# A hybrid attention and SSM layer on eight cores: denominators, squares and heads at other places in program order, last pairs through memory side by side, shorter stops

## Chip, cores and metric

The kernel runs on the eight cores of one Trainium2 chip. Each core computes a quarter (2,048 positions) of one of the two sequences, with no exchange between cores; each reads what it needs of the earlier positions itself. The metric is the device time of one launch on the slowest core, in microseconds, as a median of runs.

## What is computed

```
h = x                                         # (2, 8192, 1024) float32, one layer
q, k, v, u = split(rms_norm(h) @ W_in + b_in) # 8 q heads, 2 kv heads of 64; u has 512 columns
attn = sliding window of 128 with sinks: softmax over 128-token blocks (this block and the one before),
       denom = sum(exp(s - m)) + exp(sink - m)
ssm  = GELU(S5 scan of u over the whole sequence + D * u); ssm = ssm * sigmoid(ssm @ w_glu + b_glu)
h = h + concat(rms_norm(attn), rms_norm(ssm)) @ W_out
h = h + (silu(gate) * value) @ W_down         # gate, value: causal depthwise conv(3) of rms_norm(h) @ W_up
out = rms_norm(h)
```

## The kernel before

The program is written by hand for each engine, with semaphores; the order of the first stage comes from one list, `order()` (PLAN), which every engine's function walks and from which each takes its own work. A core goes through these stages.

**Stage A** runs over 64 tiles of 128 tokens (i = 0 to 63). For each tile ScalarE squares the input (`square`, L811: sum of squares, logarithm, exponential, giving rstd), TensorE projects it on the 512 SSM columns (`project_u`, L546), VectorE takes the product out (`u_out`, L1057). Tiles from 32 on come a second time in a layout by channel, are cast by GpSimd (L1474, `xcb`) and are scaled by rstd only in `u_out`. The square of tile t waits for `u_out` of tile t - 3, the load of a tile waits for the square three tiles before, and a load of the channel layout stands behind it on SP's queue. Eight tiles make a window, after which TensorE turns `ub` in four blocks; ScalarE (`z_act`) and VectorE (`z_vec`, L1244) take turns in copying them to Zp and Zo.

From i = NA = 40 on the attention of 17 blocks of 128 queries runs beside this (n = i - 40). One step n has, in the list's order: "early" (exponentials of block n - 1 on ScalarE, L833; copies of the turned weights of n - 2, L1231, and `heads` of n - 3 on VectorE, L1111 and L1114; scaling of the heads of n - 4, L1464, and the denominators of n - 2, L1470, on GpSimd), "u", "tile" (square, cast of xcb), "scores" (TensorE, four PSUM banks, each behind two exponentials of the block before), "weight" (n < 12: SSM input weights, X1 on VectorE L1216, X2 and xb on GpSimd L1484 and L1489), "max" (VectorE L1095 and negm L1100, then GpSimd's esk L1479), the z blocks, turned SSM weights (TensorE L635, ScalarE L868), "late" (statistics and the qT copy L883 on ScalarE, behind TensorE's `turn_att` L619). VectorE's reciprocal (L1104) is the first thing of its step. Each engine does its own work strictly in this order. Steps n = 17 to 23 have no scores; the last tiles of `u` and the last blocks end there. Turned blocks, weights and heads share two PSUM banks in turn (`tp_bank`), so each waits for the copy two before. `project_u` uses banks 6 and 7 until tile 40, then bank 6 alone; bank 7 holds the heads.

At a stop every engine waits for the last event of every semaphore in a list (PH_A with 49 names, PH_C with 31).

**Stage C**: the SSM scan over 16 pairs of groups, q = 0 to 15, in four rounds. VectorE rotates and scans (L1306 to L1336), ScalarE applies GELU in place (L934). The result must change its layout, through memory: SP writes it to `gs` and reads it back to `yrow` (rounds 0 to 2) or, pair by pair, to `z3` (round 3; L1613, L1616). ScalarE casts it to `ybq` (`by_tokens`, L1536); the last eighth is cast in two halves by ScalarE (L918) and VectorE (L1356). ScalarE also casts the gate and output weights, 10 pieces of 512 KB (`gate_weights`), in three buffers: piece i is loaded when piece i - 3 is cast.

**Stage D**: 20 GLU products (L718) in five chunks of four, sigmoid (L953), product (L1368), square (L960), sums of squares by GpSimd (L1507) and by TensorE with a column of ones (L728) in bank 2, from which VectorE copies each chunk (L1373, srow). Then the output projection (L746) and the second norm. **Stage E**: the feed-forward part, L771 and L797.

## Time and profile before

| | us |
|---|---|
| median of 3 runs | 1243.46 (1243.27 to 1294.27) |
| the profiled execution | 1244.94 |
| its span on the slowest core (core 4) | 1243.1 |
| spans of the eight cores | 1233.5 to 1243.1 |
| PE, DVE, ACT, POOL busy | 973.3, 838.8, 637.3, 407.9 |
| first and last maximum of the attention (L1095) | 235.7, 393.4 |
| first GLU product (L718) | 647.0 |

In the profile PE is TensorE's matmul, PEld its weight loads, DVE VectorE, ACT ScalarE, POOL GpSimd, SPq SyncE's queue, which issues nearly all transfers. A row of the timeline has start and duration in us, then the engine, the line and the operation, output<-inputs by the program's names, and in brackets how long the engine was idle ahead of it and what released it; "issue" means that the engine's own instruction stream was the cause. PEclk is the mean granted TensorE clock as a share of full speed, and a share between a half and one is a mix of the two levels.

### The profile page before, as it was taken

The numbers are of one execution on the slowest core, as the hardware profiler recorded it, in microseconds if no ns is written. First come the engines' busy times: TensorE is split into PE (matmuls) and PEld (weight loads), VectorE is DVE, ScalarE is ACT, GpSimd is POOL, SyncE is SP. The second block draws the span as 40 slices with busy tenths as digits, with TensorE's granted clock in tenths as the row PEclk, the third lists the DMA queues.
The fourth block names the chain that finished last, engine by engine and source line by source line (L and its number), as shares of the span: only waits on it lengthen the run. The fifth ranks groups of instructions, "written<-read, shape, count | busy, mean of one in ns | idle before, by whom it ended". The sixth has DMA issues, their size and how long they took to land.

```text
span 1243.1 us, 20071 instructions; the slowest of 8 cores (1233.5 to 1243.1 us)
## 1 busy us (share of the span) xinstructions
PE 973.3 (78%) x5728; PEld 506.4 (41%) x5728; DVE 838.8 (67%) x1346; ACT 637.3 (51%) x1287; POOL 407.9 (33%) x344
## 2 busy tenths in 40 slices
PE   3799989778786633334227898999999999999997
PEld 1455434344443321122112444555555555544443
DVE  3575758867766379899926499788888888722232
ACT  4786412467676353656245255666666666611111
POOL 0513535657642310000008100456555655500000
PEclk9999999689898765556558799999999999999999
DMA  8953244433333303321860165332233223233232
GB/s 243 312 173 125 86 152 151 138 103 103 103 120 119 102 1 53 68 54 15 206 200 3 53 238 201 141 114 103 102 131 125 103 102 116 81 109 120 102 102 102
DMA packets 51019, 148.38 MB, mean 119 GB/s; under 512 B 14344, under 2 KB 18824, under 8 KB 47696
## 3 DMA queue, kind: packets, MB, share of 16 engines
q1 hardware_dynamic: 50176, 144.74, 36.3%
q0 software_dynamic: 736, 2.36, 0.7%
q8 instruction: 49, 0.80, 0.3%
q14 instruction: 58, 0.48, 0.1%
HBM read 124.45 MB, written 20.99 MB: 117 GB/s over the span
## 4 chain that ended last, share of the span: by engine, by line
PE 58%; DVE 18%; issue 10%; DMA 5%; ACT 5%; POOL 1%; DVEq 1%; SPq 1%; ACTq 0%; POOLq 0%
PE psum L771 25%; PE psum L797 12%; PE psum L546 6%; PE psum L579 4%; PE psum L746 3%; DMA xt<-xw 3%; DVE mx L1095 2%; ACT hnb L811 2%; PE psum L602 1%; DMA gs<-Zp 1%; PE psum L593 1%; PE psum L590 1%; PE psum L718 1%; DVE xr L1392 1%; DVE wv L1323 1%
## 5 line engine op out<-in xcount | busy, mean ns | idle before, releaser
L771 PE MATMUL psum<-hn2T,wub 128*128 128x412 bf16 (+1 forms) x1760 | 308.3, 338 | 1.3 <-ACT hn2T L984 1.3
L771 PEld LDWEIGHTS psum<-hn2T,wub 128*128 128x128 bf16 x1760 | 172.1, 98 | 136.8 <-issue 3.3
L1418 DVE SCALAR_TENSOR_TENSOR accv<-psum,cw_s,accv 128x410 f32<-128x410 f32 (+1 forms) x220 | 140.7, 640 | 53.4 <-ACT accv L1002 53.4
L1531 POOL TENSOR_TENSOR actT<-accg,accv 128x410 bf16<-128x410 f32 (+1 forms) x110 | 116.4, 1058 | 126.0 <-ACT accg L1007 119.6
L797 PE MATMUL psum<-wdb,actT 128*128 128x512 bf16 x704 | 152.1, 379 | 0.0
L1418 DVE SCALAR_TENSOR_TENSOR accg<-psum,cw_s,accg 128x410 f32<-128x410 f32 (+1 forms) x220 | 139.6, 634 | 3.8 <-ACT accg L1002 3.8
L811 ACT ACTIVATE hnb<-xt 128x1024 bf16<-128x1024 f32 x64 | 67.5, 1055 | 130.8 <-DVE ub L1057 105.7
L1002 ACT ACTIVATE accv<-psum,cb_s,cw_s 128x410 f32<-128x410 f32 (+1 forms) x110 | 76.1, 692 | 76.2 <-PE psum L771 74.1
L797 PEld LDWEIGHTS psum<-wdb,actT 128*128 128x128 bf16 x704 | 68.9, 98 | 82.9
L1002 ACT ACTIVATE accg<-psum,cb_s,cw_s 128x410 f32<-128x410 f32 (+1 forms) x110 | 76.1, 692 | 30.0 <-PE psum L771 29.3
L579 PE MATMUL psum<-hnT,winq 128*128 128x512 bf16 (+2 forms) x440 | 87.6, 355 | 2.5 <-DVE tA L1075 2.5
L1503 POOL CAST mixS<-gs 128x408 bf16<-128x408 f32 (+1 forms) x20 | 19.0, 963 | 209.6 <-DVE gs L1368 209.6
L546 PE MATMUL psum<-winu,xcb 128*128 128x512 bf16 x256 | 75.9, 450 | 10.6 <-DVE ub L1057 7.7
L1020 ACT ACTIVATE osq<-ob 128x1024 bf16<-128x1024 f32 x16 | 16.9, 1057 | 125.8 <-DVE ob L1435 125.8
L1435 DVE TENSOR_TENSOR ob<-psum,hr 128x512 f32<-128x512 f32 x32 | 22.1, 692 | 76.7 <-PE psum L797 74.3
L1513 POOL CAST wub<-wus 128x2048 bf16<-128x2048 f32 x22 | 41.6, 1890 | 97.6 <-DMA wus<-wup 97.3
L546 PE MATMUL psum<-winu,hnT 128*128 128x512 bf16 x256 | 63.3, 392 | 12.2 <-ACT hnT L825 11.0
L1457 POOL TENSOR_TENSOR qT<-tA,tB 128x512 bf16<-128x512 f32 (+1 forms) x20 | 44.6, 2266 | 66.7 <-DVE tB L1075 66.7
L833 ACT ACTIVATE pbf<-psum,negm 128x256 bf16<-128x256 f32 x136 | 62.2, 486 | 7.8 <-DVE negm L1100 6.9
L1007 ACT ACTIVATE accg<-accg 128x410 f32<-128x410 f32 (+1 forms) x110 | 58.7, 534 | 1.0 <-DVE accg L1418 1.0
L579 PEld LDWEIGHTS psum<-hnT,winq 128*128 128x128 bf16 x440 | 40.5, 99 | 44.3 <-issue 5.1
L546 PEld LDWEIGHTS psum<-winu,xcb 128*128 128x128 bf16 x256 | 27.4, 113 | 47.9 <-issue 31.7
(230 smaller groups left out, 1694.5 us busy)
## 6 DMA issues: line engine op xcount, KB each, us to landing
xt<-xw SPq DMA_DIRECT2D x64, 512.0 KB, 3.9
wus<-wup SPq DMA_DIRECT2D x22, 1024.0 KB, 5.7
xc<-xc SPq DMA_DIRECT2D x32, 512.0 KB, 3.5
wds<-wdown SPq DMA_DIRECT2D x22, 512.0 KB, 3.4
xr<-xo SPq DMA_DIRECT2D x16, 512.0 KB, 3.7
hs<-xr SPq DMA_DIRECT2D x16, 512.0 KB, 2.6
hr<-hs SPq DMA_DIRECT2D x16, 512.0 KB, 4.2
out<-ob SPq DMA_DIRECT2D x16, 512.0 KB, 2.9
```

Source lines behind the costliest of these rows:

```text
L546: ins = e.matmul(ps[u_bank(t)], h, winu[:, dc, :], start=(dc == 0), stop=(dc == 7))
L579: ins = e.matmul(o[:, 0:num], winq[:, dc, ch * 128:(ch + 1) * 128], cols(hn, dc), start=(dc == 0), stop=(dc == 7))
L771: ins = e.matmul(ps[(2 * k + gv) % 8][:, 0:n + 2], wgt[:, dc, gv * 128:(gv + 1) * 128], hn2T[:, dc, t0:t0 + n + 2], start=(dc == 0), stop= ...
L797: ins = e.matmul(ps[b], actT[:, f, n * 128:(n + 1) * 128], wdb[:, f, hf * 512:(hf + 1) * 512], start=(f == 0), stop=(f == NFC - 1))
L811: e.activation(hnb[s], xt[s], AF.Square, scale=1.0 / 32, accum_out=sst[s][:, 0:1]).then_inc(*up("sq", t))
L833: e.activation(pbf[n % 2][:, h, :], ps[h // 2][:, h % 2 * 256:h % 2 * 256 + 256], AF.Exp, bias=negm[:, h:h + 1], scale=0.125, accum_out=rs ...
L1002: e.activation(acc[k % 3][:, 0:n], ps[(2 * k + gv) % 8][:, 2:n + 2], AF.Identity, bias=cb[:, ch:ch + 1], scale=cw3[:, ch, 2:3]).then_inc(* ...
L1007: e.activation(a, a, AF.Silu).then_inc(*up("silu", k))
L1418: e.scalar_tensor_tensor(a, ps[(2 * k + gv) % 8][:, 1 - i:n + 1 - i], cw3[:, ch, 1 - i:2 - i], a, ALU.mult, ALU.add).then_inc(*up("tap", ( ...
L1457: e.tensor_tensor(dst, a, b, ALU.add).then_inc(*up("rope_add", (w, h, cj)))
L1513: e.tensor_copy(wub[fc % 2] if fc else wub0, wus if fc else wus0).then_inc(*up("wu", fc))
L1531: e.tensor_tensor(actT[:, fc, t0:t0 + n], accg[k % 3][:, 0:n], accv[k % 3][:, 0:n], ALU.mult).then_inc(*up("act_out", k))
```

## The change

It does the following.

- Stage A, attention steps: GpSimd's denominators of block n - 1 are summed in step n (behind X2 for n < 12, ahead of esk for n = 12 to 16, the last at the end of step 17) instead of in step n + 1; esk no longer waits for them. GpSimd's cast of a tile stands ahead of the scaling of the heads. ScalarE's square stands at the end of the step. VectorE's `heads` stands behind `u_out`. The last tiles (60 on) are projected in banks 6 and 7 in turn.
- `ssm_in` is merged into `consts2`. PH_A has 7 names, PH_C 8.
- Stage C: pieces 0 to 2 of the gate weights are loaded at the end of round 2, pieces 3 to 8 ahead of the last round's pairs; ScalarE casts pieces 0 to 5 ahead of them and `by_tokens` of round 2 one pair earlier. The last four pairs' writes to memory and reads back are issued staggered, with a second semaphore for odd pairs. The sigmoid table is loaded, and piece 9 cast, ahead of the last half cast.
- Stage D: the sums of squares use banks 2 and 4 in turn.

```diff
--- before.py
+++ after.py
-ssm_in prep_v prep_a lb_b lb_a lb_x lb_tp lb pw_keep
+prep_v prep_a lb_b lb_a lb_x lb_tp lb pw_keep
-PH_A = ("w_vec w_pool sq ln rstd hn hn_tp hnT xcb bub_f u_acc u_out z_tp z_act z_vec z_edge acc rope_a rope_b rope_add v_out v_tiles "
-        "prep_v prep_a lb_b lb_a lb_x lb_tp lb pw_keep score mx neg expo esk esk_exp den rden pT pt0 pt1 pv att att_sq "
-        "att_ln att_rstd att_hn att_tp att_mix").split()
+PH_A = "z_tp z_act z_vec xcb pw_keep att_hn att_mix".split()
-PH_C = ("arg ang sin absv cos decay coef bu_pre pre swap state st_copy bu rot_v rot_sum scan rot y_acc y_out gelu "
-        "g_out y_in y_in0 y_in1 y_in2 y_in3 y_bf y_bf1 w_glu w_out warm").split()
+PH_C = "y_acc gelu w_out warm y_bf y_bf1 g_out g_outb".split()
...
     def u_bank(t):
-        return 6 + t % 2 if t < NA else 6
+        return 6 + t % 2 if t < NA or t >= NA + 20 else 6
...
             if t >= 2:
-                e.wait_ge(*at("u_out", t - 2 if t <= NA else t - 1))
+                e.wait_ge(*at("u_out", t - 1 if NA < t <= NA + 20 else t - 2))
+            if t == NA + 21:
+                e.wait_ge(*at("att_sq", 16))
...
             c, m = divmod(p, 2)
             e.wait_ge(*at("gsum", p))
-            if m == 0 and c > 0:
-                e.wait_ge(*at("gms", c - 1))
-            e.matmul(ps[2][0:1, 0:8 * GC[c][1]], ones, sq2[2 * p % 4][:, 0:8 * GC[c][1]], start=(m == 0), stop=(m == 1)).then_inc(*up("gss", p))
+            if m == 0 and c > 1:
+                e.wait_ge(*at("gms", c - 2))
+            e.matmul(ps[2 + 2 * (c % 2)][0:1, 0:8 * GC[c][1]], ones, sq2[2 * p % 4][:, 0:8 * GC[c][1]], start=(m == 0), stop=(m == 1)).then_inc(*up("gss", p))
...
             if step == "tile":
-                if n + 2 < NT:
+                if n < NA:
                     square(n + 2)
...
             if step == "step" and n == "dt":
-                e.wait_ge(*end("ssm_in"))
                 e.wait_ge(*end("consts2"))
                 e.activation(pr["dt"], pr["dt"], AF.Exp).then_inc(*up("prep_a", "dt"))
...
+            if step == "late" and NA + n + 2 < NT:
+                square(NA + n + 2)
...
             if k == 3:
-                for i in range(3):
+                for i in range(6):
                     gate_weights(i)
             for q in range(4 * k, 4 * k + 4):
                 e.wait_ge(*at("y_out", (q, 1)))
                 yy = yq(2 * q, 2)
                 e.activation(yy, yy, AF.Gelu_apprx_tanh).then_inc(*up("gelu", q))
-                if k > 0 and q % 4 == 1:
+                if k > 0 and q % 4 == (0 if k == 3 else 1):
                     by_tokens(e, k - 1)
                 if q >= 12:
-                    for i in ((3, 4, 5), (6, 7), (8,), (9,))[q - 12]:
+                    for i in ((), (6, 7), (8,), ())[q - 12]:
                         gate_weights(i)
+
+        e.activation(gs[0][:, 0:2], scalars, AF.Sigmoid).then_inc(*up("warm", "sigmoid"))
+        gate_weights(9)
         half_by_tokens()
-
-        e.activation(gs[0][:, 0:2], scalars, AF.Sigmoid).then_inc(*up("warm", "sigmoid"))
...
-            if step_ == "early" and 0 <= n - 3 < 17:
-                heads(n - 3)
+            if step_ == "tile" and 0 <= n - NA - 3 < 17:
+                heads(n - NA - 3)
...
             j0, nb = GC[c]
             e.wait_ge(*at("gss", 2 * c + 1))
-            e.tensor_copy(srow[0:1, 8 * j0:8 * (j0 + nb)], ps[2][0:1, 0:8 * nb]).then_inc(*up("gms", c))
+            e.tensor_copy(srow[0:1, 8 * j0:8 * (j0 + nb)], ps[2 + 2 * (c % 2)][0:1, 0:8 * nb]).then_inc(*up("gms", c))
...
+        def by_channel(t):
+            e.wait_ge(*at(f"xc_in{t % 2}", t))
+            e.wait_ge(*(buffer_free() if t < XT + 4 else at("u_acc", t - 4)))
+            e.tensor_copy(xcb[t % 4], xc[t % 2].rearrange("p (c t) -> p c t", c=8)).then_inc(*up("xcb", t))
+
+        def denominators(n):
+            i = n % 2
+            e.wait_ge(*at("esk_exp", n))
+            if n >= 2:
+                e.wait_ge(*at("att", n - 2))
+            e.tensor_tensor(rden[i], rsum[i], esk[i], ALU.add).then_inc(*up("den", n))
...
+            if step == "early" and NA + n < NT:
+                by_channel(NA + n)
             if step == "early" and 0 <= n - 4 < 17:
                 e.wait_ge(*at("att_rstd", n - 4))
                 if n > 4:
                     e.wait_ge(*at("att_tp", n - 5))
                 e.tensor_scalar(attb, att, arstd, None, ALU.mult).then_inc(*up("att_hn", n - 4))
-            if step == "early" and 0 <= n - 2 < 17:
-                i = n % 2
-                e.wait_ge(*at("esk_exp", n - 2))
-                if n - 2 >= 2:
-                    e.wait_ge(*at("att", n - 4))
-                e.tensor_tensor(rden[i], rsum[i], esk[i], ALU.add).then_inc(*up("den", n - 2))
-            if step == "tile" and n >= XT:
-                e.wait_ge(*at(f"xc_in{n % 2}", n))
-                e.wait_ge(*(buffer_free() if n < XT + 4 else at("u_acc", n - 4)))
-                e.tensor_copy(xcb[n % 4], xc[n % 2].rearrange("p (c t) -> p c t", c=8)).then_inc(*up("xcb", n))
+            if step == "tile" and XT <= n < NA:
+                by_channel(n)
             if step == "max":
+                if n >= 12:
+                    denominators(n - 1)
                 e.wait_ge(*at("neg", n))
-                if n >= 2:
-                    e.wait_ge(*at("den", n - 2))
                 e.tensor_tensor(esk[n % 2], sinkb, negm, ALU.add).then_inc(*up("esk", n))
             if step == "weight":
                 e.wait_ge(*at("prep_v", ("pw", 2)))
                 if n > 0:
                     e.wait_ge(*at("lb_x", n - 1))
                 e.tensor_tensor(v4(X2), *lb_factors(n, 1), ALU.mult).then_inc(*up("lb_b", n))
+                if n > 0:
+                    denominators(n - 1)
                 e.wait_ge(*at("lb_b", n))
                 e.wait_ge(*at("lb_a", n))
                 if n >= 2:
                     e.wait_ge(*at("lb_tp", n - 2))
                 e.tensor_tensor(xb[n % 2], X1.rearrange("p (g n) -> p g n", g=8), X2.rearrange("p (g n) -> p g n", g=8), ALU.subtract).then_inc(*up("lb_x", n))
+            if step == "late" and n == 17:
+                denominators(16)
...
-                    e.dma_start(out=dst, in_=src).then_inc(*up("ssm_in", "all", 16))
+                    e.dma_start(out=dst, in_=src).then_inc(*up("consts2", "all", 16))
...
         for k in range(3):
+            if k == 2:
+                e.wait_ge(*at("rot", (11, 1)))
+                for i in range(3):
+                    gate_weights(i)
             e.wait_ge(*at("gelu", 4 * k + 3))
             e.dma_start(out=gs_d[:, 8 * k:8 * k + 8, :], in_=yq(8 * k, 8)).then_inc(*up("g_out", k, 16))
             e.wait_ge(*at("g_out", k))
             for g in range(8):
                 e.dma_start(out=yrow[k][16 * g:16 * g + 16].rearrange("p (t n) -> p t n", t=8), in_=gs_v[:, 8 * k + g]).then_inc(*up("y_in", k, 16))
-        e.wait_ge(*at("rot", (11, 1)))
-        for i in range(6):
+        for i in range(3, 9):
             gate_weights(i)
-        for q in range(12, 16):
+
+
+        def pair_out(q):
             e.wait_ge(*at("gelu", q))
-            e.dma_start(out=gs_d[:, 2 * q:2 * q + 2, :], in_=yq(2 * q, 2)).then_inc(*up("g_out", q, 16))
-            e.wait_ge(*at("g_out", q))
+            e.dma_start(out=gs_d[:, 2 * q:2 * q + 2, :], in_=yq(2 * q, 2)).then_inc(*up("g_outb" if q % 2 else "g_out", q, 16))
+
+        def pair_in(q):
+            e.wait_ge(*at("g_outb" if q % 2 else "g_out", q))
             for g in (2 * q, 2 * q + 1):
                 e.dma_start(out=z3[16 * (g - 24):16 * (g - 24) + 16].rearrange("p (t n) -> p t n", t=8), in_=gs_v[:, g]).then_inc(*up(f"y_in{q - 12}", q, 16))
-            for i in ((6, 7, 8), (9,), (), ())[q - 12]:
-                gate_weights(i)
+        pair_out(12)
+        pair_out(13)
+        pair_in(12)
+        pair_out(14)
+        pair_in(13)
+        pair_out(15)
+        gate_weights(9)
+        pair_in(14)
+        pair_in(15)
```

## Rows read from the trace of the kernel before

**Rows 1.** page, part 4: the chain that ended last, shares of the span by line

```profile
PE psum L771 25%; PE psum L797 12%; PE psum L546 6%; PE psum L579 4%; PE psum L746 3%; DMA xt<-xw 3%; DVE mx L1095 2%; ACT hnb L811 2%; PE psum L602 1%; DMA gs<-Zp 1%; PE psum L593 1%; PE psum L590 1%; PE psum L718 1%; DVE xr L1392 1%; DVE 
```

**Rows 2.** windows: us, busy (instructions) of PE, PEld, DVE, ACT, POOL, PEclk, DMA share

```profile
264.00:355.80 91.80, 70.19 (x615) 39.36 (x613) 66.39 (x92) 66.23 (x225) 62.25 (x53) 0.89 0.32 103
...
395.90:436.40 40.50, 26.19 (x160) 12.82 (x158) 13.41 (x25) 17.09 (x49) 13.76 (x14) 0.79 0.29 99
...
647.00:690.00 43.00, 30.65 (x106) 10.35 (x106) 23.97 (x25) 20.84 (x40) 31.29 (x31) 0.82 0.11 38
```

**Rows 3.** waits in 264 to 396 us: waiter <- waited for: us in total, times, longest

```profile
DVE rden L1104 <- POOL rden L1470: 31.1, 13, 2.7
```

**Rows 4.** timeline: start us, duration us, engine, line, operation, count, idle before

```profile
277.53 0.59 PE L619 MATMUL psum<-ident_b,attb 128*128 128x128 bf16 x4 [4.66 <-DVE Zp L1244]
...
284.22 1.06 ACT L811 ACTIVATE hnb<-xt 128x1024 bf16<-128x1024 f32 x1 [1.68 <-DVE ub L1057]
...
285.96 1.00 ACT L868 ACTIVATE LB<-psum 128x1024 bf16<-128x1024 bf16 x1
...
287.35 0.58 ACT L883 ACTIVATE qT<-psum 128x512 bf16<-128x512 bf16 x1
...
366.17 0.39 PE L590 MATMUL psum<-mask_s,ident_b 128*128 128x512 bf16 x1
...
366.99 2.29 DVE L1095 TENSOR_REDUCE mx<-psum 128x8 f32<-128x2048 f32 x1 [1.61 <-PE psum L593]
...
369.89 0.47 ACT L833 ACTIVATE pbf<-psum,negm 128x256 bf16<-128x256 f32 x1 [1.58 <-DVE negm L1100]
...
373.79 0.38 PE L590 MATMUL psum<-mask_s,ident_b 128*128 128x512 bf16 x1 [0.21 <-ACT pbf L833]
```

**Rows 5.** timeline of VectorE and GpSimd in attention steps

```profile
280.97 1.94 POOL L1484 TENSOR_TENSOR X<-pwi,bt 128x1024 f32<-128x1024 f32 x1
...
282.29 1.18 DVE L1114 SCALAR_TENSOR_TENSOR psum<-att 128x512 f32<-128x512 f32 x1
...
288.26 1.56 POOL L1464 TENSOR_SCALAR attb<-att,ast 128x512 bf16<-128x512 f32 x1
...
364.01 0.70 DVE L1114 SCALAR_TENSOR_TENSOR psum<-att 128x512 f32<-128x512 f32 x1
```

**Rows 6.** L1095 (median, first and last start); then the timeline of the stage's end

```profile
L1095 DVE TENSOR_REDUCE mx<-psum x17: 2276/2280/2292, 235.7 to 393.4; 128x8 f32<-128x2048 f32 x17
...
406.61 3.62 PE L546 MATMUL psum<-winu,xcb 128*128 128x512 bf16 x8
...
436.42 0.75 DVE L1057 SCALAR_TENSOR_TENSOR ub<-psum,sst,bub_s 128x512 bf16<-128x512 f32 x1 [2.21 <-PE psum L546]
...
440.46 0.69 DVE L1244 COPY Zp<-psum 128x1024 bf16<-128x1024 bf16 x1 [1.18 <-PE psum L554]
...
443.93 3.48 DVE L1268 TENSOR_SCALAR cs_s<-cs_s,sgn_s 128x512 f32<-128x512 f32 x1 [2.78 <-issue]
```

**Rows 7.** chain in 600 to 700 us: start us, us, what

```profile
620.39 6.26 DMA gs<-Zp
...
633.99 3.70 DMA gs<-Zp
...
638.10 4.83 DMA z<-gs
```

**Rows 8.** timeline: last y_out, half copy, table load, first GLU product

```profile
624.25 0.48 DVE L1336 SCALAR_TENSOR_TENSOR Zp<-Zo,dsk_s,psum 128x257 f32<-128x257 bf16 x1 [0.16 <-PE psum L681]
...
643.01 2.15 ACT L918 ACTIVATE Zo<-z 128x1024 bf16<-128x1024 f32 x1 [9.46 <-DMA z<-gs]
...
645.18 1.28 ACT L942 ACT_TABLE_LOAD   x1
...
647.02 6.60 PE L718 MATMUL psum<-Zo,wglub 128*128 128x416 bf16 x20 [22.87 <-DVE ones L1360]
```

**Rows 9.** groups by line, 647 to 690 us: busy us, mean ns | idle before

```profile
L728 PE MATMUL psum<-sq,ones 128*1 128x408 f32 (+1 forms) x20 | 10.2, 599 | 11.5 <-DVE srow L1373 9.4 <-POOL sq L1507 2.1
```

2 lines of the change are left out of this document (1 added, 1 removed).

## The prediction, made before the changed kernel was run

> **What bounds the kernel now.** I read the page's chain first: about 37% of the span is two long runs of TensorE work in the feed-forward part (L771, L797), which nothing in the diff touches [rows 1]. Whatever changes happens before it and shifts it. So I looked for the stages where the chain hops between engines: the attention steps, the change to the SSM scan, its end, and the gating. In the windows of the attention stage no engine is full: nine steps (n = 3 to 11) take 91.8 us with TensorE 70, VectorE 66, ScalarE 66, GpSimd 62 busy; in the last window TensorE's mean granted clock is 0.79, so it spent some 40% of it at the lower of its two levels [rows 2]. The list of waits says what the steps wait for: VectorE waits 31.1 us, 13 times, for GpSimd's sum of the denominators, and the reciprocal behind it heads the VectorE step [rows 3].
>
> **Part 1, denominators (the 17 full steps).** Before, one step is a ring: maximum, negm, GpSimd's esk, its scaling of att (1.56 us, [rows 5]), only then den, then VectorE's reciprocal, copies, heads, u_out, X1, maximum. It takes 10.2 us (91.8 / 9). The new order puts den(n-1) right behind X2 or ahead of esk, a step earlier, where its inputs have long been there. The 2.4 us (31.1 / 13) go, and with the queues' other rows I asked what is late next. Behind den on GpSimd's queue nothing new is held: xb waits for VectorE's X1 anyway.
>
> Next are three rings. (a) ScalarE. Last score quarter's mask to maximum 0.82 (366.17 to 366.99), maximum to exponentials 2.90 (to 369.89), exponentials to the next last mask 3.90 (to 373.79): 7.62, the floor of any step [rows 4]. In the steps with SSM weights ScalarE does more between: scores and eight transposes, about 1.3 from the mask (an estimate: the 0.82 between mask and maximum, and half as much again for the transposes), LB copy to the qT copy 1.39 (285.96 to 287.35), qT to the next 0.50 (estimate from its 0.58), and then the square. **The square is moved** from a place where ScalarE only waited (1.68 idle ahead of it) to behind the qT copy; it takes 1.74 (284.22 to 285.96), and what stands behind it on the queue is the next step's exponentials, for which the maximum waits. Ring: 1.3 + 1.39 + 0.50 + 1.74 + 3.90 = 8.9 [rows 4]. Its transfer (xload waits for the square) is used three steps later, so that is covered. (b) VectorE alone: 66.4 / 9 = 7.4 busy a step, no bound. (c) VectorE through GpSimd. Heads now stand behind u_out, so att_sq falls where GpSimd's X2 runs. From maximum: 2.90 to esk, 0.2 for it and 1.0 for the xcb cast that now stands ahead of the scaling (both estimates, from the 1.56 of the scaling), 1.6, X2 1.94, that is 7.7; att_sq ends 0.56 after X2 (282.29 + 1.18 against 280.97 + 1.94) [rows 5], then X1 and its hand-over 1.15: 9.4 per step. If instead the overlap cost a fixed 0.48 (1.18 against 0.70 in steps without X2), (c) would be at 8.9. I take 9.4, since the row's end follows X2's end. The Trainium skill (SBUF — State Buffer, "SBUF: two separate sides") says the pair of ports that VectorE and GpSimd share is a lock, held for a whole instruction, and that a two-input VectorE operation blocks; by it the step is 9.4, by a fixed price 8.9, 2 us less in all.
>
> Steps with a z copy: on ScalarE (n = 3, 9, 11) one copy more, 0.9: 9.8. On VectorE (n = 2, 4, 10, 12) turn_att waits for the z copy, which stands behind negm (4.66 us wait, [rows 4]), then qT follows at once and the exponentials half a microsecond later. Now the square's 1.74 stands between. From mask: 0.82 + 2.6 to negm's end, 0.8 z copy and hand-over, 0.7 att transposes, qT 0.5, square 1.74, exponentials 3.90: 11.1, just what such a step took before. Sum for n = 3 to 11: 3 x 9.8 + 2 x 11.1 + 4 x 9.4 = 89.2 against 91.8; for n = 12 to 15: 11.1 + 3 x 7.62 = 34.0 against 37.5 (355.8 to 393.4, [rows 2, 6]). That is 6.1. Off it come 1.5, because where TensorE runs at the lower clock the projection takes 3.6 instead of 1.9 and the heads no longer fill that time, and 1 us in step 2 for the same reason. **Part 1: -3.6** (bounds: +4, if three or more steps run slow; -9 if (c) is at 8.9 and clocks stay up).
>
> **Part 2, the attention's end (steps 17 to 24).** Before, from the last maximum (393.4) to the last z copy (440.5): 47.1 us. In it the reciprocal waits for den(16), which stands behind a scaling that waits for ScalarE's square and logarithm; later every u_out waits for a projection (2.21 + 0.75 = 2.96 a tile; with 0.3 of hand-over off, the projection itself takes 1.9), because one bank is used [rows 6]. New, from the maximum M: exponentials end M+6.7; z copy and statistics, qT copy at 8.1 to 9.1 (no square ahead of them); second half of the turned weights, projection 57 from 9.3, u_out(57) at 11.6 after the heads; att scaling of tile 15 at 13.7, u_out(58) 15.3; projection, u_out(59) 18.2; u_out(60) 21.2; then 1.9 each from two banks, the last held to 27.9 by the xc load behind the cast of tile 61; last z copy 4.0 later (436.42 to 440.46): M+31.9. That is 15.2 less at the high clock. At the low clock a projection costs 3.62 instead of 1.9 [rows 6]; the last window's 0.79 would hit three of the seven, 5 us; some of it lies beside the heads. I take **-11** (bounds -6 and -15).
>
> **Part 3, shorter stops.** PH_A goes from 49 to 7 names. After the last z copy VectorE issues for 2.78 us before cs1 starts, with 49 waits and one for cl_in in it [rows 6]: 42/50 of it is 2.3. **-2.2**. PH_C goes from 31 to 8, in part behind the table load; counted in part 4. The merging of ssm_in into consts2 makes VectorE's nsink wait for five small loads issued four tiles earlier: nothing, as ScalarE waited for the same ones in that step; uncovered it would be one transfer, some 4 us.
>
> **Part 4, end of the scan.** Three transfers to memory (the first 6.26, the last 3.70 us) and one back (4.83) stand in the chain [rows 7]: each pair_out waits for the previous pair's way back. The 6.26 stands behind three weight loads. New: weights 3 to 8 are issued ahead of the first pair. VectorE ends the last pair at 624.7 as before (624.25 + 0.48, [rows 8]); by_tokens, which held gelu 14 and 15, stands behind gelu 12, so gelu(15) ends at about 625.6. pair_out(15) at 625.7 takes 3.7 (the row of the one alone on the queues), pair_in(15) issues at 629.5 and 630, landing 4.8 later: the two half copies start at about 634.6 instead of 643.0. **-8.4** (if the last out takes the first one's 6.26: -6; more than -10 would need it under 2.2). On SP, pair_in(14), (15) and the first up-weights stand behind pair_out(15) and gate_weights(9); the latter is 512 KB, which ends before 630 if it takes no longer than 3.7. Then the table load: it stood between copy and first GLU product, 643.01 to 647.02 = 4.0 [rows 8]; now it is in the wait for the transfers: copy 2.15, eight waits and memset about 0.65: 2.8, **-1.2**. The Trainium skill (ScalarE: Activation LUTs, "What ACT_TABLE_LOAD costs") puts a switch at 1.28 us plus a drain of 1.38; the row shows 1.28 and no drain behind, since the activation starts at 646.5. By the page this item would be -2.6, so the total 1.4 better.
>
> **Part 5, gating.** TensorE waits 9.4 us, four times, for srow before the first square-sum of a chunk [rows 9], as one bank holds the sums. With two banks it waits for GpSimd's gsum; two other products wait for that 2.1 us together, so about 1 each is what stays: 4 x (2.35 - 1) = 5.4 at most; GpSimd is 31 of 43 us busy in this stretch [rows 2], so some comes back. **-4** (bounds -2 and -5.5).
>
> Sum: 3.6 + 11 + 2.2 + 8.4 + 1.2 + 4 = 30.4. The profiled execution took 1244.9 (span 1243.1 and 1.8 around it), 1.5 above the median of the runs. 1244.9 - 30.4 = 1214.5, and less the 1.5: **1213 us**.
>
> **Rivals.** (A) The forecast, 1205 to 1221: 0.56. (B) Attention gives back its gain: the moved square holds the exponentials in every weight step, and the tail's projections run at the low clock. For: ScalarE's ring has no slack, mean clock 0.79. Against: VectorE's 31 us of waits were real. Part 1 at 0, part 2 at -6: total 22, **1222**. 0.2. (C) Steps at 8.9 and a tail at high clock: parts 1 and 2 at -9 and -15, the rest at its better bounds -20 (2.2, 10, 2, 5.5): 44, **1200**. For: denser work keeps the clock up. Against: z steps. 0.12. (D) The last pairs stay serial, as transfers queue behind each other: part 4 at -3 instead of -9.6: **1220**. 0.08. (E) Slower. One mechanism: heads behind u_out leave VectorE idle during each projection, and gaps on TensorE drop its clock through the stage. A low step costs 1.7 for the projection and by the same ratio about 0.8 for 16 transposes, 2.5; all 25 steps: 62, less 30: **1275**. It decides from the 13th such step on. The window of nine steps before shows 0.89 [rows 2], so 0.04.
>
> Range for 8 in 10: from near C to beyond B, **1202 to 1226**. Faster by over 2% (what a measurement of this kernel can tell) is below 1218.6: all of C, most of A (0.5), a little of B and D: 0.68; within 2%: 0.28; slower: 0.04.
>
> **What would show it.** The reciprocal no longer waits in the attention stage; maxima 9.4 apart in n = 5 to 8 with the square directly ahead of the exponentials; z steps at 11; last z copy 32 to 38 after the last maximum; under 0.6 us of issue before cs1; first GLU product 3 us after its copy and the copy about 10 us after the last y_out; no srow among TensorE's waits. Wrong it would be if granted clocks in the attention windows move by more than 0.05, or if weight loads hold the first gelu of the last four pairs.

## The result, and the profile after

The changed kernel takes **1209.44 us** (median of 4 runs, 1208.6 to 1211.41), the kernel before 1243.37 in the same session: a ratio of 0.9735, 95% interval 0.9715 to 0.9755, or 33.9 us less. The forecast was 1213 with a gain of 30.4. The profiled execution has a span of 1207.2 us on its slowest core (core 7; 1199.3 to 1207.2 over the eight), against 1243.1 before. Some launches, whatever the kernel, ran 2 to 10% longer, with a lower granted clock on the cores of one die or of both: the medians given here and below count them, the ratios and their intervals leave them out.

To see where the time went, I cut each trace at the starts of the same lines and took, for each stretch, the median over the eight cores (us):

| stretch | before | after | change | forecast |
|---|---|---|---|---|
| first to last maximum | 156.9 | 150.8 | -6.1 | -3.6 |
| to the last z copy | 47.1 | 33.3 | -13.8 | -11 |
| to cs1 | 3.5 | 1.1 | -2.4 | -2.2 |
| to the last y_out | 180.2 | 179.7 | -0.5 | 0 |
| to the first half copy | 18.4 | 11.4 | -7.0 | -8.4 |
| to the first GLU product | 4.0 | 2.9 | -1.1 | -1.2 |
| to the gates' rows (`gcol`) | 40.4 | 38.9 | -1.5 | -4 |
| to the first up-projection | 82.4 | 81.6 | -0.8 | 0 |

The lines are those of the forecast; the feed-forward part behind them is unchanged (312.3 and 159.3 us, before 312.4 and 159.2).

The windows of the same three stages as in [rows 2], core 7 (length, busy us and instructions of PE, PEld, DVE, ACT, POOL, then PEclk). The second runs from the last maximum to the last z copy; the row of [rows 2] starts 2.5 us later in the stage and ends 4 us earlier, so behind the three rows stands the same stretch of the kernel before (core 4):

```profile
264.90:353.30 88.40, 69.02 (x613) 38.47 (x612) 69.68 (x93) 68.04 (x227) 66.52 (x53) 0.94 0.33 109
387.40:420.50 33.10, 25.41 (x228) 15.89 (x226) 17.34 (x29) 21.56 (x58) 14.13 (x13) 0.92 0.41 130
615.50:654.00 38.50, 25.55 (x101) 8.93 (x102) 27.21 (x25) 20.89 (x40) 33.93 (x31) 0.94 0.13 42
```

```profile
393.40:440.50 47.10, 30.08 (x228) 16.16 (x225) 17.16 (x29) 20.03 (x56) 13.76 (x14) 0.82 0.27 90
```

Every stage is shorter with about the same work in it (228 products of TensorE in the attention's end in both kernels), and the granted clock rose in each: 0.89 to 0.94, 0.82 to 0.92, and 0.82 to 0.94 in the gating. The last window holds what limits the gating now: GpSimd is 33.9 of 38.5 us busy. The page's chain, which answers to [rows 1], has kept its two long runs, now under L770 and L796:

```profile
PE psum L770 25%; PE psum L796 13%; PE psum L545 5%; PE psum L578 4%; DMA xt<-xw 3%; PE psum L745 3%; ACT pbf L832 3%; ACT hnb L810 2%; DVE mx L1096 2%; DVE wv L1324 1%; DVE xr L1393 1%; PE psum L592 1%; PE psum L589 1%; DVE tm L1297 1%; PE psum L601 1%
```

**One plain weight step** (core 7, timeline, columns as in [rows 4]), the answer to [rows 3 to 5]. It repeats every 9.08 us:

```profile
305.10 2.28 DVE L1096 TENSOR_REDUCE mx<-psum 128x8 f32<-128x2048 f32 x1
...
306.44 1.05 ACT L810 ACTIVATE hnb<-xt 128x1024 bf16<-128x1024 f32 x1
...
307.72 0.20 DVE L1105 RECIPROCAL rden<-rden 128x8 f32<-128x8 f32 x1
307.93 0.20 POOL L1486 TENSOR_TENSOR esk<-sink_s,negm 128x8 f32<-128x8 f32 x1 [0.19 <-DVE negm L1101]
308.08 1.04 POOL L1455 CAST xcb<-xc 128x1024 bf16<-128x1024 f32 x1
309.09 1.56 POOL L1479 TENSOR_SCALAR attb<-att,ast 128x512 bf16<-128x512 f32 x1
310.63 1.94 POOL L1491 TENSOR_TENSOR X<-pwi,bt 128x1024 f32<-128x1024 f32 x1
310.76 0.69 DVE L1112 TENSOR_TENSOR att<-psum,rden 128x512 f32<-128x512 f32 x1 [0.57 <-POOL attb L1479]
311.56 1.56 DVE L1115 SCALAR_TENSOR_TENSOR psum<-att 128x512 f32<-128x512 f32 x1
313.04 1.21 DVE L1217 TENSOR_TENSOR X<-pwr,bt 128x1024 f32<-128x1024 f32 x1
314.00 1.02 ACT L866 ACTIVATE LB<-psum 128x1024 bf16<-128x1024 bf16 x1 [1.89 <-PE psum L634]
314.18 2.28 DVE L1096 TENSOR_REDUCE mx<-psum 128x8 f32<-128x2048 f32 x1
```

The reciprocal starts with no wait (31.1 us of them before, [rows 3]). The ring of the forecast stands there link by link: maximum to esk 2.83 (forecast 2.90), cast 1.0, scaling 1.56, X2 1.94, then L1115, which needs about 0.7 us elsewhere (386.30 in the last steps: 0.70), ends 0.55 after X2 ends, then X1 and the next maximum. The square stands directly ahead of the exponentials, and ScalarE still has 1.89 us idle ahead of the LB copy.

**A step whose z copy is VectorE's** (core 7), 12.09 us from 332.35 to 344.44:

```profile
334.97 0.69 DVE L1245 COPY Zp<-psum 128x1024 bf16<-128x1024 bf16 x1
...
335.81 0.38 PE L618 MATMUL psum<-ident_b,attb 128*128 128x128 bf16 x4 [2.65 <-DVE Zp L1245]
...
338.36 2.69 PE L545 MATMUL psum<-winu,xcb 128*128 128x512 bf16 x8
...
341.23 0.75 DVE L1058 SCALAR_TENSOR_TENSOR ub<-psum,sst,bub_s 128x512 bf16<-128x512 f32 x1 [1.87 <-PE psum L545]
...
342.68 0.70 DVE L1115 SCALAR_TENSOR_TENSOR psum<-att 128x512 f32<-128x512 f32 x1
343.12 0.39 PE L592 MATMUL psum<-kT,qT 64*128 64x256 bf16 x2
343.30 1.22 DVE L1217 TENSOR_TENSOR X<-pwr,bt 128x1024 f32<-128x1024 f32 x1
```

TensorE waits 2.65 us for the copy; the projection behind it takes 2.69 us where a plain step's takes 1.89, and u_out, the heads and X1 stand behind it one after another. The scores were done at 343.51, so ScalarE's side would have allowed the maximum at 11.2 us. VectorE's side took 0.9 longer; by an estimate from the two durations of the projection, 0.8 of that is TensorE's lower clock.

**The end of attention** and the stop (core 7), which answer to [rows 6]:

```profile
L1096 DVE TENSOR_REDUCE mx<-psum x17: 2276/2284/2292, 236.8 to 387.4; 128x8 f32<-128x2048 f32 x17
```

```profile
389.15 1.89 PE L545 MATMUL psum<-winu,xcb 128*128 128x512 bf16 x8
...
420.46 0.69 DVE L1245 COPY Zp<-psum 128x1024 bf16<-128x1024 bf16 x1 [1.99 <-PE psum L553]
421.60 3.70 DVE L1269 TENSOR_SCALAR cs_s<-cs_s,sgn_s 128x512 f32<-128x512 f32 x1 [0.45 <-DVE Zp L1245]
```

**The end of the scan** (core 7; first the queue of transfers, then ScalarE, then two pieces of the chain), which answers to [rows 7, 8]; the last y_out starts at 601.32 and takes 0.48:

```profile
602.99 0.38 SPq L1629 DMA_DIRECT2D gs<-Zp  x1
603.46 0.38 SPq L1609 DMA_DIRECT2D wstD<-wout  x1
604.38 3.09 SPq L1634 DMA_DIRECT2D z<-gs  x4
```

```profile
601.97 0.61 ACT L934 ACTIVATE Zp<-Zp 128x514 f32<-128x514 f32 x1
602.61 1.28 ACT L941 ACT_TABLE_LOAD   x1
603.90 0.20 ACT L941 ACTIVATE gs<-scalars 128x2 f32<-128x2 f32 x1
...
612.80 2.16 ACT L918 ACTIVATE Zo<-z 128x1024 bf16<-128x1024 f32 x1 [1.73 <-DMA z<-gs]
```

```profile
602.99 3.32 DMA gs<-Zp
...
607.06 5.66 DMA z<-gs
```

The last fence is from the chain of waits: one store and one load where before there were three and one. The table load stands in the wait for the transfers.

**Gating** (core 7, 615 to 655 us, groups by line), which answers to [rows 9]:

```profile
L1514 POOL CAST mixS<-gs 128x408 bf16<-128x408 f32 (+1 forms) x20 | 22.0, 1123 | 194.8 <-DVE gs L1369 194.8
...
L1369 DVE TENSOR_TENSOR gs<-gs,Zp 128x408 f32<-128x408 f32 (+1 forms) x15 | 17.4, 1184 | 6.0 <-ACT gs L954 6.0
...
L727 PE MATMUL psum<-sq,ones 128*1 128x408 f32 (+1 forms) x20 | 8.5, 505 | 12.1 <-POOL sq L1518 12.1
```

The wait for srow (9.4 us) is gone and a wait for GpSimd's sum, 2.1 before, is 12.1 now. The stage won 1.5 us.

### The profile page after: what moved, and what is told of

Same layout as the page of the kernel before. It is cut to its first block, busy times and chain, and to the rows that moved or that the text cites. A ratio compares the mean times of both kernels' runs of the same rounds, so it can differ in the third digit from the quotient of the medians.

```text
span 1207.2 us, 19730 instructions; the slowest of 8 cores (1199.3 to 1207.2 us)
## 1 busy us (share of the span) xinstructions
PE 956.3 (79%) x5728; PEld 502.8 (42%) x5728; DVE 847.0 (70%) x1346; ACT 638.2 (53%) x1287; POOL 417.2 (35%) x344
## 4 chain that ended last, share of the span: by engine, by line
PE 57%; DVE 18%; issue 10%; ACT 7%; DMA 5%; POOL 1%; DVEq 1%; SPq 1%; ACTq 0%; POOLq 0%
PE psum L770 25%; PE psum L796 13%; PE psum L545 5%; PE psum L578 4%; DMA xt<-xw 3%; PE psum L745 3%; ACT pbf L832 3%; ACT hnb L810 2%; DVE mx L1096 2%; DVE wv L1324 1%; DVE xr L1393 1%; PE psum L592 1%; PE psum L589 1%; DVE tm L1297 1%; PE psum L601 1%
## 5 line engine op out<-in xcount | busy, mean ns | idle before, releaser
L770 PE MATMUL psum<-hn2T,wub 128*128 128x412 bf16 (+1 forms) x1760 | 308.2, 338 | 1.3 <-ACT hn2T L985 1.3
L770 PEld LDWEIGHTS psum<-hn2T,wub 128*128 128x128 bf16 x1760 | 172.1, 98 | 136.8 <-issue 3.2
L796 PE MATMUL psum<-wdb,actT 128*128 128x512 bf16 x704 | 152.1, 379 | 0.0
L796 PEld LDWEIGHTS psum<-wdb,actT 128*128 128x128 bf16 x704 | 68.9, 98 | 83.0
L1514 POOL CAST mixS<-gs 128x408 bf16<-128x408 f32 (+1 forms) x20 | 22.0, 1123 | 194.8 <-DVE gs L1369 194.8
L545 PE MATMUL psum<-winu,xcb 128*128 128x512 bf16 x256 | 65.0, 402 | 8.6 <-DVE ub L1058 5.4
L678 PE MATMUL psum<-P,CL 128*128 128x257 bf16 x32 | 11.5, 358 | 44.3 <-DVE P L1331 44.3
```

Of the source, the lines that this page charges most:

```text
L545: ins = e.matmul(ps[u_bank(t)], h, winu[:, dc, :], start=(dc == 0), stop=(dc == 7))
L770: ins = e.matmul(ps[(2 * k + gv) % 8][:, 0:n + 2], wgt[:, dc, gv * 128:(gv + 1) * 128], hn2T[:, dc, t0:t0 + n + 2], start=(dc == 0), stop= ...
L796: ins = e.matmul(ps[b], actT[:, f, n * 128:(n + 1) * 128], wdb[:, f, hf * 512:(hf + 1) * 512], start=(f == 0), stop=(f == NFC - 1))
```

## The experiments

Each kernel was timed beside the kernel before, which itself read 1243.4 us with the change and 1244.3 to 1245.9 with the experiments, so the ratios are what to compare. "G" in the expectations is the theory that in the weight steps GpSimd's row of work, with the turns that it takes with VectorE, sets the step. The lengths are cut as in the table above, the steps are medians of cores 1, 3, 5 and 7. In short:

| kernel | ratio to before (95%) | steps n = 5 to 8 | maxima | to last z copy | y_out to half copy | gating |
|---|---|---|---|---|---|---|
| before | 1 | 9.98, 9.97, 9.97, 10.63 | 156.9 | 47.1 | 18.4 | 40.4 |
| after | 0.9735 (0.9715, 0.9755) | 9.08, 9.08, 9.08, 9.09 | 150.8 | 33.3 | 11.4 | 38.9 |
| e1 denominators back | 0.9879 (0.9856, 0.9901) | 10.47, 10.47, 10.82, 11.37 | 166.2 | 35.8 | 11.6 | 39.1 |
| e2 square back | 0.9770 (0.9751, 0.9789) | 9.09, 9.09, 9.08, 9.35 | 148.2 | 40.4 | 11.8 | 38.9 |
| e3 heads back | 0.9773 (0.9751, 0.9795) | 9.75, 9.75, 9.74, 10.41 | 155.1 | 34.1 | 11.7 | 39.1 |
| e4 before, denominators alone | 0.9927 (0.9908, 0.9947) | 8.99, 8.97, 8.97, 10.23 | 147.8 | 45.2 | 18.5 | 41.0 |
| e5 old places to step 12 | 0.9717 (0.9705, 0.9730) | 8.99, 8.98, 8.97, 10.23 | 148.7 | 33.3 | 11.1 | 39.0 |
| e6 product to bf16 | 0.9712 (0.9697, 0.9726) | | 150.8 | 33.1 | 11.6 | 34.5 |
| e7 one bank of sums | 0.9750 (0.9737, 0.9763) | | 150.8 | 33.7 | 11.3 | 41.0 |
| e8 pairs one after another | 0.9777 (0.9759, 0.9794) | | 150.6 | 33.2 | 15.5 | 39.0 |
| e9 one bank for u | 0.9754 (0.9738, 0.9769) | 9.09, 9.08, 9.08, 9.08 | 150.6 | 36.4 | 11.7 | 38.8 |
| e10 long stops | 0.9762 (0.9736, 0.9789) | | 150.8 | 33.7 | 11.4 | 39.1 |
| e11 e5 and e6 | 0.9691 (0.9678, 0.9704) | 8.99, 8.97, 8.98, 10.23 | 147.7 | 33.1 | 11.9 | 33.6 |
| e12 e11, last store earlier | 0.9695 (0.9681, 0.9708) | | 148.7 | 33.4 | 12.4 | 33.5 |

(There e10's stop, last z copy to cs1, is 3.5 us; it is 1.1 to 1.2 in all the others but before and e4.)

**e1: the denominators back.**

```diff
+            if step == "early" and 0 <= n - 2 < 17:
+                denominators(n - 2)
...
-                if n >= 12:
-                    denominators(n - 1)
                 e.wait_ge(*at("neg", n))
+                if n >= 2:
+                    e.wait_ge(*at("den", n - 2))
...
-                if n > 0:
-                    denominators(n - 1)
                 e.wait_ge(*at("lb_b", n))
...
-            if step == "late" and n == 17:
-                denominators(16)
```

> The changed kernel with GpSimd's denominators back at their old place (step n + 1, behind the scaling of the heads; esk waits for them). Theory S (the sum's place is what shortened the steps): the ring is closed again, and worse than before, because the cast now stands ahead of the scaling: from a maximum 2.8 to negm, 0.2 esk, 1.0 cast, 1.6 scaling, 0.3 den, then reciprocal 0.2, copies 1.3, u_out 0.7, heads 1.6, X1 1.1: about 11.0 in a plain weight step against 9.08, 9.8 against 7.61 from n = 13 on. First to last maximum 170 to 176 (median of cores) against 150.8, total about 1230. Rival Q (the other moves, square, heads and cast, made the gain): under 154, total under 1213.

1229.78 us. The waits, core 7, 265 to 388 us (waiter, waited for: us in total, times, longest):

```profile
DVE rden L1105 <- POOL rden L1462: 37.9, 12, 3.5
```

The ring is back, and it costs 18 us of the total ((0.9879 - 0.9735) x 1243.4), 15.4 of them between the maxima. I had the total, and the steps half a microsecond too long, hence 170 to 176 between the maxima. With denominators late, the changed order (166.2) is worse than the old order (156.9): the cast (1.04 us) now stands in the ring too, and the steps n = 13 and 14 take 9.33 us where the old order takes 8.36.

**e4: the denominators alone**, in the kernel before (the reverse of e1's edit there).

> The kernel before with one part of the change alone: the denominators at their new place. Theory G: VectorE's row of work (reciprocal, copies, heads, u_out, X1, maximum) is 7.8 to 8.3 us and nothing longer is in the ring, since scaling stands ahead of the cast and the square fills ScalarE's pause: plain weight steps 8.3 against 9.97 before and 9.08 after, z steps on VectorE 10.1 against 11.1 and 12, 7.6 to 8 from n = 13: first to last maximum 141 to 145, better than the whole change's 150.8. Last maximum to last z copy 43 to 47. Total about 1227. Rival A (square and heads had to move for the steps to get short): first to last maximum 150 or more, total 1236 or more.

1235.46 us: 8.97 a step, not 8.3, and the rival's bound for the total was nearer. The timeline of core 5:

```profile
303.02 0.70 DVE L1114 SCALAR_TENSOR_TENSOR psum<-att 128x512 f32<-128x512 f32 x1
303.08 2.43 POOL L1485 TENSOR_TENSOR X<-pwi,bt 128x1024 f32<-128x1024 f32 x1
...
304.30 2.29 DVE L1216 TENSOR_TENSOR X<-pwr,bt 128x1024 f32<-128x1024 f32 x1
305.47 1.18 POOL L1456 TENSOR_TENSOR rden<-rsum,esk 128x8 f32<-128x8 f32 x1
```

My mistake was to take the heads out of X2's way and stop there. Now X2 first waits for L1114 (2.43 us instead of 1.94), and X1, 1.22 us alone, takes 2.29: it ends 1.08 after X2. Whichever of VectorE's two-input operations comes next pays. So between the maxima this one edit gives 9.1 us, more than the whole change (6.1), and at the attention's end 1.9 of 13.8. The whole advantage over the change lies in the first three steps: from maximum 0 to maximum 3 they take 25.5 us (median of the cores), 28.9 in the changed kernel and 27.2 before; steps 3 to 11 take 87.9 and 87.8. There e4 is shorter in the steps with VectorE's z copy (11.7 and 11.1 us against 12.1) and longer in steps 8 and 9 (10.2 and 10.4 against 9.1).

**e2: the square back.**

```diff
-                if n < NA:
+                if n + 2 < NT:
                     square(n + 2)
...
-            if step == "late" and NA + n + 2 < NT:
-                square(NA + n + 2)
```

> The changed kernel with ScalarE's square back at its old place (ahead of the copies of the turned blocks). Theory G (in plain weight steps the ring through GpSimd's esk, cast, scaling and X2 and VectorE's att_sq and X1 sets 9.08, not ScalarE): the maxima stay within 1 us in all (first to last 150 to 152), and only the stage's end gets longer, since the z copy and the statistics stand behind the square again: 36 to 38 from last maximum to last z copy against 33.3; total 1212 to 1214. Rival A (ScalarE's ring with the square, 8.9 by the forecast, sets or nearly sets the steps, and the z steps on VectorE): the steps get shorter by 0.5 or more, first to last maximum 145 or less.

1216.77 us. The plain step stays at 9.08, as Theory G said: the square lies in ScalarE's slack at either place. Between the maxima the old place is even 2.6 us better, of which 2.2 lie in the first three steps. But the end of attention takes 40.4, 7.1 more than the changed kernel's, and more than I expected. Waits there, core 5 of e2, 387 to 428 us, then core 7 of the changed kernel, 387.4 to 420.5:

```profile
POOL attb L1477 <- ACT ast L878: 13.1, 3, 5.0
ACT hnb L810 <- DVE ub L1056: 12.4, 5, 4.7
```

```profile
POOL attb L1479 <- ACT ast L878: 4.1, 2, 2.6
```

At its old place the square waits for u_out, which frees its buffer, and the attention's statistics, and with them the scaling on GpSimd, queue behind it. These gaps also show in the clock. From 387 to 418 us, core 5 of e2, then core 5 of e9 (below), where the stage is held up too, but TensorE waits more often and more briefly:

```profile
387.00:418.00 31.00, 21.21 (x155) 11.92 (x153) 12.74 (x24) 16.91 (x48) 13.63 (x13) 0.78 0.37 126
387.00:418.00 31.00, 21.46 (x173) 12.27 (x171) 14.12 (x26) 17.59 (x51) 14.10 (x13) 0.94 0.40 136
```

**e3: the heads back** ahead of u_out (behind the copies, as before), the rest as changed.

```diff
-            if step_ == "tile" and 0 <= n - NA - 3 < 17:
-                heads(n - NA - 3)
+            if step_ == "early" and 0 <= n - 3 < 17:
+                heads(n - 3)
```

> The changed kernel with VectorE's heads back ahead of u_out. Theory G: in plain weight steps att_sq still ends about half a microsecond behind X2, and u_out's 0.7 now comes after it: 9.7 against 9.08. In the steps where VectorE copies a z block (n = 2, 4, 10, 12) the heads run while TensorE still projects: 11 instead of 12. First to last maximum 151 to 154, total 1210 to 1213. Rival A: no change in plain steps (under 9.2), z steps unchanged at 12.

1216.11 us, more than the 1210 to 1213 expected; 9.75 a step (9.7 expected), 155.1 between the maxima (151 to 154). Of VectorE's waits, 265 to 353 us on core 5, the first is

```profile
DVE att L1112 <- POOL attb L1479: 9.8, 7, 1.6
```

Early heads wait for the scaling of att, which now stands behind the cast; late ones wait 2.4 us in all for it (changed kernel, core 7, 4 times), since u_out fills that time. L1115 ends 0.55 us after X2 at either place, and u_out's 0.74 us, which in the changed kernel lies ahead of it, now comes behind: that is the 0.67 by which the step is longer. The move costs 0.8 us at the end of attention when undone, and the z-on-VectorE steps gain little from undoing it (11.34 and 11.94 against 12.03 and 12.09).

**e5: old places up to step 12.** The square, the heads and the casts stand where they stood until n = 12, the denominators at the new place throughout.

```diff
-                if n < NA:
+                if n < NA + 13:
                     square(n + 2)
...
-            if step == "late" and NA + n + 2 < NT:
+            if step == "late" and n >= 13 and NA + n + 2 < NT:
                 square(NA + n + 2)
...
+            if step_ == "early" and 0 <= n - 3 and n < 13:
+                heads(n - 3)
-            if step_ == "tile" and 0 <= n - NA - 3 < 17:
+            if step_ == "tile" and n - NA >= 13 and n - NA - 3 < 17:
                 heads(n - NA - 3)
...
-            if step == "early" and NA + n < NT:
+            if step == "early" and n >= 13 and NA + n < NT:
                 by_channel(NA + n)
...
```

> The changed kernel with the square, the heads and the per-channel copies at their former places for steps 0 to 12 and at the new ones from step 13 on; the denominators at the new place throughout. Theory G (in the middle steps GpSimd's and VectorE's shared turn sets 9.0 to 9.1 us wherever the square stands, and the new places pay only in the last steps): steps as in the run with the denominators alone, the stretch from the first to the last maximum 147 to 149 us where the changed kernel took 150.8, the stretch after it still 33 to 34 us, the whole 2 to 3 us below the changed kernel's 1209.4, so 1206.5 to 1208. Rival (the order of the middle steps has to match that of the last, because the work that is handed over at step 13 is late by most of a step): steps 13 and 14 give the 3 us back, and the whole stays at 1209 to 1211.

1209.75 us, which is in the rival's range; 148.7 and 33.3: both stretches as expected, and no price at the changeover but 0.4 us in step 13. The ratio, 0.9717, is 2 us better than the change's, though the two intervals overlap, so the total doesn't show a gain; the stretch itself (2.1 us, and 3.1 in e11) carries the reading. So the change's moves in steps 0 to 12 bought nothing once the denominators had moved: steps 3 to 11 take the same (88.1 and 87.8 us), and the first three, 25.8 against 28.9, are what they cost.

**e9: one bank for u** at the end of attention.

```diff
-        return 6 + t % 2 if t < NA or t >= NA + 20 else 6
+        return 6 + t % 2 if t < NA else 6
```

(with the waits of the kernel before; these are the banks of the projection, not of the transposes that the expectation names)

> The changed kernel with the transposes' outputs of the last four tiles in one bank again, each behind the copy of the tile before. The stretch from the last maximum to the last copy of the convolution's output fell from 47.1 to 33.3 us, 2.8 more than the prediction's 11. Theory U (the second bank is the step from 36 to 33, the rest is heads and squares in front): 36 to 37.5 us and 1212 to 1214. Rival (the squares in front of the copies alone did it, and the bank is idle when it is wanted): 33 to 34 us, 1209 to 1210.5.

1213.69 us, 36.4: Theory U. The second bank is worth 3.1 us, and of the 13.8 saved the parts undone one by one give 7.1 (square), 3.1 (bank), 2.5 (denominators), 0.8 (heads): 13.5. The cast's place was not undone alone.

**e10: the long stops**, both lists as before, with g_outb added.

```diff
-PH_A = "z_tp z_act z_vec xcb pw_keep att_hn att_mix".split()
+PH_A = ("w_vec w_pool sq ln rstd hn hn_tp hnT xcb bub_f u_acc u_out z_tp z_act z_vec z_edge acc rope_a rope_b rope_add v_out v_tiles "
...
-PH_C = "y_acc gelu w_out warm y_bf y_bf1 g_out g_outb".split()
+PH_C = ("arg ang sin absv cos decay coef bu_pre pre swap state st_copy bu rot_v rot_sum scan rot y_acc y_out gelu "
...
```

> The changed kernel with both stops waiting for their former lists of counters (the new counter among them). The prediction priced the short first stop at 2.2 us and the second with the early table load at 1.2 us. Theory P (a list costs its checks one after another and nothing else): 3.4 to 3.6 us from the last copy to the constants where the changed kernel has 1.1, 2.9 to 4.0 us from the first half copy to the first GLU product, so 1211.8 to 1213. Rival (the checks of the first stop fall where the engine would wait for a transfer behind it): 1.1 us of stop saved is lost again in the next stretch, and the time is within 1 us of 1209.5.

The first stop costs 2.4 us, no part of it lost again. The second half of the expectation was too open: the stretch from half copy to GLU product is 2.9 with the long list as with the short. So the 1.1 us saved there is the table load's, and the two dozen further waits of PH_C cost nothing; that they fall beside the half copy's 2.2 us is the likely reason. The median of 1215.81 is higher than these 2.4 us explain; the interval of its ratio (0.9736 to 0.9789) does hold them.

**e8: the last pairs one after another**, the weights still loaded ahead.

```diff
-        pair_out(12)
-        pair_out(13)
-        pair_in(12)
-        pair_out(14)
-        pair_in(13)
-        pair_out(15)
-        gate_weights(9)
-        pair_in(14)
-        pair_in(15)
+        for q in range(12, 16):
+            pair_out(q)
+            pair_in(q)
+            if q == 13:
+                gate_weights(9)
```

> The changed kernel with the stores and loads of the last four pairs of outputs issued one pair after another again, each load behind its own store; the scratch buffers stay apart, and the shorter stops and the early table load stay. The stretch from the last output's scaling to the first half copy is 11.4 us in the changed kernel and 18.4 before. Theory H (the seven us are the overlap of the transfers): 16.5 to 18.5 us, the time 1214.5 to 1216.5. Rival D (the transfers' order was only a part, since the first DMAs are done before the last output anyway, and the shorter waits behind them are the rest): 13 to 15 us and 1211 to 1213.

15.5 us, between the two theories, and 1216.6 us, at the upper end of Theory H's. The chain of core 0:

```profile
596.72 3.34 DMA gs<-Zp
...
601.47 4.82 DMA gs<-Zp
...
607.25 3.45 DMA gs<-Zp
...
611.45 5.08 DMA z<-gs
```

Against [rows 7] there are the same four transfers, but the first takes 3.34 instead of 6.26: the 2.9 us between 18.4 and 15.5 is that first store, freed of the weights issued ahead of it. On all eight cores pair 13's store took 5.0 to 7.5 us before and 3.3 to 3.7 in e8. The overlap is worth 4.1. (e8 also keeps the new places of the weights' casts and of by_tokens; neither was timed alone.)

**e7: one bank for the sums of squares.**

```diff
-            if m == 0 and c > 1:
-                e.wait_ge(*at("gms", c - 2))
-            e.matmul(ps[2 + 2 * (c % 2)][0:1, ...
+            if m == 0 and c > 0:
+                e.wait_ge(*at("gms", c - 1))
+            e.matmul(ps[2][0:1, ...
```

(VectorE's copy reads that bank)

> The changed kernel with the sums of squares back in one bank, so that each group's first sum waits for the copy of the group before. The prediction priced the second bank at 4 us. Theory W (the wait was only moved: what the copy no longer holds up, GpSimd's sum does, about 1 us at each): the stretch from the first GLU product to the gates' rows is 39.9 to 40.6 us where the changed kernel has 38.9, and the time 1210 to 1211.5. Rival (the second bank is worth its full price, and another part of the change cost time in this stretch): 42 to 43 us and 1212.5 to 1214.

1213.17 us. Gating takes 41.0, 2.1 more: a little above Theory W's 1.7 and half of what the prediction gave the bank. (e4, which has the gating of the kernel before, reads 41.0 where that read 40.4: half a microsecond is within what the same code gives.) The group on core 7, 615 to 655 us, has both waits again, and in about the same sum as the changed kernel's 12.1:

```profile
L727 PE MATMUL psum<-sq,ones 128*1 128x408 f32 (+1 forms) x20 | 9.7, 578 | 12.5 <-DVE srow L1374 10.3 <-POOL sq L1518 2.2
```

**e6: the gated product straight to bf16**, which removes GpSimd's 20 casts.

```diff
-            e.tensor_tensor(g, g, y, ALU.mult).then_inc(*up("gated", k))
+            o = mixS[:, m, 8 * j0:8 * (j0 + nb)].rearrange("p (j t) -> p j t", t=8)
+            e.tensor_tensor(o, g, y, ALU.mult).then_inc(*up("gated", k))
...
-            e.tensor_copy(mixS[:, m, 8 * j0:8 * (j0 + nb)], gs[k % 3][:, 0:8 * nb]).then_inc(*up("mix_s", k))
...
```

(the square reads the product from mixS)

> The changed kernel with VectorE's gated product written straight to bf16 in its last place, the square reading it there, and GpSimd's 20 casts of the gated stage gone. The stretch from the first GLU product to the first projection by the gates' rows is 38.9 us in the changed kernel; in it the casts took 22.0 us of GpSimd and the square sums of TensorE waited 12.1 us for GpSimd's sum. Theory S (GpSimd, 34 of 38 us busy, sets this stretch): it falls by 4 to 8 us, to 31 to 35, and the kernel takes 1201.5 to 1205.5. Rival T (TensorE's GLU products and ScalarE's sigmoids, which alternate, set it, and the waits at the square sums are idle time that the next products would have spent anyway): it falls by less than 1.5 us, the waits reappear at the GLU products, and the time is 1208 to 1209.5. If VectorE's product, with a bf16 output and nothing of GpSimd's to dodge, becomes shorter than 1184 ns, that goes to Theory S.

Gating falls by 4.4 us to 34.5, in Theory S's range, but the time, 1209.41 us, misses the 1201.5 to 1205.5 expected, and the ratio of 0.9712 stands for 2.9 us of the total: the stretches behind (to the first up-projection, and the feed-forward part) are 0.2, 0.6 and 0.7 longer in this profile. Core 7, 615 to 655 us:

```profile
L1370 DVE TENSOR_TENSOR mixS<-gs,Zp 128x408 bf16<-128x408 f32 (+1 forms) x15 | 13.9, 941 | 6.4 <-ACT gs L953 6.3
...
L727 PE MATMUL psum<-sq,ones 128*1 128x408 f32 (+1 forms) x20 | 9.2, 541 | 7.3 <-POOL sq L1518 7.3
```

The wait at the square sums fell from 12.1 to 7.3, and VectorE's product from 1184 to 941 ns. That is the cast's absence and not the format: the shortest product of this form takes 865 ns in the changed kernel (f32) and 866 in e6 (bf16), the median 1232 and 897.

**e11: both improvements.**

> Both of the first two edits of this set together: former places up to step 12, and the gated product straight to bf16. They lie in stretches 200 us apart, so the gains should add: Theories G and S give 1199 to 1203; if only the order of the middle steps pays, 1206.5 to 1208; if only the product does, 1201.5 to 1206.

**1206.01 us**, 3 more than the slowest I expected, and at the upper end of what the product alone was expected to give (1201.5 to 1206); so the stretches carry the reading, not the total. The gains do add: 147.7 and 33.6 are 8.4 us less in the two stretches, of which 5.5 reach the total ((0.9735 - 0.9691) x 1243.4); in the profile the stretches around them are 0.5 to 0.9 longer each (11.9 to the half copy, 313.2 of feed-forward), for which I have no cause. It beats both kernels; against the change's interval its own, 0.9678 to 0.9704, lies apart.

**e12: the last store ahead of pair 13's loads.**

```diff
         pair_out(14)
-        pair_in(13)
         pair_out(15)
+        pair_in(13)
         gate_weights(9)
```

(against e11; the last store has a counter of its own, and ScalarE's cast of piece 8 stands behind the last gelu)

> The kernel with both improvements (former places up to step 12, product straight to bf16), and at the end of the scan the last pair's store issued right behind the store of the pair before, ahead of the loads of pair 13, with a counter of its own, and ScalarE's cast of weight 8 behind the last gelu. In the changed kernel the last store was issued at 602.99, 1.4 us after the queue could have taken it, since the last gelu ended at 602.58 behind a 1.13 us cast and the loads of pair 13 (1.37 us) stood in the queue. Theory Q (the queue's order and the cast hold the last store): the stretch from the last output's scaling to the first half copy falls from 11.4 to 11.9 us to 10.0 to 10.6, and the kernel takes 1204 to 1205.3 where the same without this edit took 1206.0. Rival (the transfers share the same engines, so a store that is issued earlier only takes longer, beside the loads of pair 12 and the weights): the store's duration rises from 3.3 to 4.5 us or more, the stretch stays within 0.5 us, and so does the time.

1205.4 us, ratio 0.9695: no difference from e11. The end of the scan even reads 12.4. Core 3, chain:

```profile
606.50 6.81 DMA z<-gs
```

My premise was wrong: I took 1.4 us for the store's delay from core 7 of the changed kernel, but the last gelu can't start before y_out ends (601.80), and the store went 1.2 us after that. On its seven other cores, and on six of e11's eight, it went 0.8 after already, as it does in e12 (603.01 against 602.22). So there was almost nothing to gain, and what the new order did was to move time from one transfer to another: the last store takes 2.1 to 3.0 us over the cores (3.8 to 5.1 in e11, 3.3 to 5.1 in the changed kernel), the last load 6.8 to 8.7 (4.0 to 5.6 in e11, 4.1 to 5.7 in the changed kernel). The rival had the right outcome and named the wrong transfer: the store gets shorter and the load longer. Issued within 3.6 us on that queue are three pairs' loads, a 512 KB weight and the 1 MB behind them; that these share the engines is the likely reason, and no run here took the weights away to show it.

## Why the prediction was right, and where its steps were not

The total was 3.6 us off. Its sign came from the terms named; that its size came so close is partly luck, as the misses nearly cancel: the attention and the stop gave 5.5 us more than forecast, the scan's end and the gating 4.0 less, and the stretches without a term 1.3 more. The terms one by one:

- **The denominators** were the main lever, as Part 1 had it: e1 (18 us lost without them) and e4 (9.1 us gained by them alone). The reciprocal's wait is gone and ring (c), forecast at 9.4, measured 9.08; the row that VectorE's statistics end 0.56 after X2 was the right one to use (0.55 measured). The Trainium skill (SBUF — State Buffer, "SBUF: two separate sides") has the pair of ports that VectorE and GpSimd share locked for a whole instruction, and VectorE blocked where it reads two SBUF inputs; the traces agree: L1112, with one input in PSUM, takes its 0.69 us beside X2, while L1115 (here) and X1 (in e4) last until X2's end and 0.55 and 1.08 us beyond.
- **The steps with a z copy** were wrong both ways. On ScalarE I added 0.9 for the copy; it costs nothing (9.08), as it falls into the 1.9 us in which ScalarE waits for the turned weights. On VectorE I took 11.1 from ScalarE's side, and ScalarE's side was ready at 11.2; what I left out was VectorE's own, with heads and X1 behind a projection that can only start after the transposes: 12.0. Over steps 3 to 11 the two roughly cancel (89.2 forecast, 87.7 measured); steps 12 to 15 came out as forecast, 34.0; steps 0 to 2 cost 1.8 (2.1 on the four cores), where I had taken 1.
- **The allowances for a low clock**: the one in the steps (1.5, and 1 in step 2) named a real cost and its place. Every plain step's projection takes 1.89 us, but in the steps with VectorE's z copy (n = 2, 4, 10, 12) core 7 has 2.73, 2.18, 2.69 and 2.18, 2.2 us more in all. The other (4.2 of 15.2 at the attention's end) was mostly not due: the end took 33.3, 1.4 above the 31.9 for the high clock, at a granted clock of 0.95 (median of the cores) where the same stretch had 0.82 before. I read the low clock as a property of the stage; it depended on the gaps (with the square back, e2, it is 0.83, with one bank for u, e9, 0.93). By the text's own mark, a clock moved by over 0.05, this step was wrong, in the favourable direction.
- **The stop**: 2.4 for 2.2. **The table load**: 1.1 for 1.2, all of it the load. In the changed trace a gelu ends at 602.58, the load runs 602.61 to 603.89, the sigmoid starts at 603.90: 1.28 us again. The Trainium skill (ScalarE: Activation LUTs, "What ACT_TABLE_LOAD costs") adds a drain of 1.38 us to a switch; none shows here, and the item came out at the row's value and not at the 2.6 that the drain would have made it.
- **The end of the scan**: 7.0 for 8.4. From y_out's start to the half copy I had 10.35 (634.6 - 624.25) and the cores took 10.8 to 11.7, core 7 11.48. The mis-sized term is the last store with the last load: 8.5 forecast, 8.7 to 9.6 measured, median 9.3. Which of the two is long differs by core: 3.32 and 5.66 on core 7, 5.06 and 4.52 on core 0. Another 0.3 is that the last load is issued 0.75 after the store has landed (0.41 before), behind pair 14's. (The rest is that core 4 of before, at 18.8, was above its median of 18.4.) Of the 7.0, 2.9 comes from weights that no longer stand ahead of the first store (e8).
- **Gating** was the term that failed: 4 forecast, 1.5 measured. I took 1 us as what a wait for GpSimd's sum would keep, from products that had waited 2.1 together. But GpSimd had been ahead only because TensorE was stopped at srow; with that gone it became the limit, and nearly every square sum waits for it (12.1 us in all). "GpSimd is 31 of 43 us busy" was the row that said so, and it deserved more than a bound; its casts even grew, from 963 to 1123 ns each, probably because they meet VectorE's products more often now. e6 confirms it from the other side.

My expectation for e4 missed for the same reason as Part 5: I removed one hold and did not ask what would be held next. The merging of ssm_in, priced at nothing, was not timed alone.

## What to carry to other kernels

Break a ring at the one operation that is late without need, and then time that edit alone before reordering the rest: here one early sum gave more between the maxima alone (9.1 us) than together with the reordering around it (6.1), while the square's move paid only in the last steps, where its wait for a buffer had stood ahead of other engines' work. An order may be right in one phase of a loop and wrong in another. Before pricing a removed wait, add up the busy time of the engine that ends the second latest: here GpSimd was busy for 31 of 43 us, and without the wait for 34 of 38.5. Where so little is left, the wait will mostly change its name, and the better edit takes work off that engine.

## What the runs showed of the hardware that I had not expected

- A VectorE operation with two inputs in SBUF and a GpSimd operation delay each other both ways, and the delay moves with the order: X2 1.94 alone and 2.43 behind L1114; X1 1.22 alone and 2.29 behind X2; GpSimd's tiny sum of 128x8, 0.25 alone (386.80 in the changed kernel's last steps: 0.25) and 1.18 behind X1.
- A product of two f32 tiles costs VectorE the same with a bf16 output as with an f32 one (866 and 865 ns at the shortest); GpSimd's casts beside it brought its median to 1232 ns (897 without them).
- With another pair's loads issued behind a store instead of ahead of it, the store got shorter and the load that follows it got longer by as much or more (e12 against e11: store 2.1 to 3.0 us for 3.8 to 5.1, load 6.8 to 8.7 for 4.0 to 5.6).
- The granted clock followed the gaps and not the amount of work. From the last maximum to the last z copy every one of these kernels has the same products of TensorE; the clock (median of the cores) is 0.82 before, 0.83 in e2, 0.93 in e9 and 0.95 in the changed kernel. TensorE was busy for nearly the same share in e2 and in e9 (core 5: 27.3 of 40.2 us and 25.6 of 36.2). What differs is how the waits lie. On core 5 of e2 TensorE works for 1.3 us between 389.5 and 395.9 and for 0.4 between 403.8 and 408.0, and runs at 1.2 GHz after each; e9 has one such stretch (0.4 us of work between 388.7 and 392.2), and from 396 to 418 its waits of 0.4 to 1.6 us with some 2 us or more of work between them leave it at 2.4 GHz. Inside one changed step the clock fell too, after the 2.65 us wait for a z copy (0.60 from 337.0 to 340.7 us, most of it at 1.2 GHz), and was back at 2.4 GHz in the next stretch:

```profile
337.00:340.70 3.70, 3.70 (x23) 2.29 (x22) 1.39 (x2) 3.52 (x13) 2.84 (x2) 0.60 0.43 106
```
